# A convolution's output projection: the second token block of its first slot moves behind the first block's last slot

## The diff under test

In the tensor program alone, the second half (token block 1) of `conv_out0` is taken from its place right behind the first half and put behind the first half of `conv_out3`, ahead of the second half of `conv_out1`. `t_slot` did both halves of a slot. The orders of ScalarE and VectorE and all their waits are as before.

```diff
     pe.wait_ge(sig("split_lo"), SPLIT["conv0"])
-    t_slot("conv_out0", 0, xs_b, 0, True)
+    t_half("conv_out0", 0, xs_b, 0, 0, True, False)
     pe.wait_ge(sig("split_lo"), SPLIT["conv1"])
     t_half("conv_out1", 0, xs_b, 2, 0, False, False)
     pe.wait_ge(sig("split_lo"), SPLIT["conv2"])
     t_half("conv_out2", 0, xs_b, 4, 0, False, False)
     pe.wait_ge(sig("split_lo"), SPLIT["conv3"])
     t_half("conv_out3", 0, xs_b, 6, 0, False, True)
+    t_half("conv_out0", 0, xs_b, 0, 1, True, False)
     t_half("conv_out1", 0, xs_b, 2, 1, False, False)
     t_half("conv_out2", 0, xs_b, 4, 1, False, False)
     pe.wait_ge(sig("normed"), 5)
```

## The computation

```python
def short_conv_mixer(h, w_in, conv_w, w_out):
    gb, gc, v = jnp.split(h @ w_in, 3, axis=-1)
    u = gc * v
    conv = lax.conv_general_dilated(u, conv_w[:, None, :], ...)   # depthwise, causal, width 3
    return (gb * conv) @ w_out
...
        x = layer_norm(DEEPNORM_ALPHA * x + g1[:, None, :] * y, ln1_g[l], ln1_b[l])
        h = modulate(x, sh2, sc2)
        y = swiglu(h, ffn_w_gate[l], ffn_w_up[l], ffn_w_down[l])
```

## Baseline

| | |
|---|---|
| time, median of 3 runs | 947.96 us (946.98 to 957.7) |
| profiled execution: its own time, its span | 952.75 us, 951.5 us |
| TensorE matmul busy | 902.6 us, 95% of the span |
| VectorE, ScalarE busy | 739.4 us (78%), 487.6 us (51%) |
| 402 to 436 us, around the change: TensorE busy, granted clock | 29.71 of 34 us, 0.95 |
| 470 to 600 us, the feed-forward behind it: TensorE busy, granted clock | 128.68 of 130 us, 1.00 |

### Its profile

How to read it: one execution, slowest core, us unless ns; L and a number is a source line. 1 busy time by engine, 2 the same in 40 slices (tenths; PEclk the granted TensorE clock), 3 DMA queues, 4 the chain that set the end, 5 groups by cost and what they waited for, 6 DMA issues and landing times.

```text
span 951.5 us, 12887 instructions
## 1 busy us (share of the span) xinstructions
PE 902.6 (95%) x5152; PEld 775.7 (82%) x5152; DVE 739.4 (78%) x997; ACT 487.6 (51%) x651; POOL 72.9 (8%) x152
## 2 busy tenths in 40 slices
PE   5899988999999999998999999999999899999996
PEld 4889878888888898878888888788876788888885
DVE  5577766988877789977998977889888788675555
ACT  5686545444544644544444544576465454454451
POOL 5000001000000010001000000030000101000000
PEclk9989998999999999999999999999999999999998
DMA  6635647888885578555888886356553886556421
GB/s 237 253 135 195 247 157 259 318 326 301 323 312 199 221 289 324 208 184 232 329 319 311 321 333 223 133 182 225 206 208 128 314 315 243 193 192 228 177 89 45
DMA packets 33548, 224.44 MB, mean 236 GB/s; under 512 B 4225, under 2 KB 4753, under 8 KB 7505
## 3 DMA queue, kind: packets, MB, share of 16 engines
q1 hardware_dynamic: 22208, 155.33, 43.2%
q0 software_dynamic: 10960, 67.92, 20.0%
q10 hardware_dynamic: 320, 0.37, 0.1%
HBM read 222.54 MB, written 1.06 MB: 235 GB/s over the span
## 4 chain that ended last, share of the span: by engine, by line
PE 77%; DVE 10%; ACT 7%; issue 3%; DMA 2%; POOL 1%; SPq 0%; ACTq 0%; DVEq 0%
PE ps L385 26%; PE ps L415 25%; PE ps L384 11%; PE ps L401 3%; ACT hi L785 3%; DVE lo L1210 3%; DMA landing<-in_weights 2%; PE ps L437 2%; PE ps L387 2%; PE ps L403 2%; PE ps L481 1%; DVE landing L1287 1%; PE ps L472 1%; PE ps L497 1%; PE ps L464 1%
## 5 line engine op out<-in xcount | busy, mean ns | idle before, releaser
L1210 DVE TENSOR_TENSOR lo<-landing,hi 128x2048 fp32r<-128x2048 f32 x136 | 308.7, 2286 | 40.1 <-ACT hi L785 39.9
L385 PE MATMUL ps<-xs_a,hi 128*128 128x512 f32 x816 | 282.8, 396 | 2.5 <-DVE lo L1210 2.5
L785 ACT ACTIVATE hi<-landing 128x2048 fp32r<-128x2048 f32 x136 | 256.7, 1907 | 13.7 <-DMA landing<-in_weights 13.7
L384 PE MATMUL ps<-xs_a,lo 128*128 128x256 f32 x714 | 199.1, 279 | 0.0
L385 PEld LDWEIGHTS ps<-xs_a,hi 128*128 128x128 f32 x816 | 147.6, 188 | 32.4 <-issue 4.2
L384 PEld LDWEIGHTS ps<-xs_a,lo 128*128 128x128 f32 x714 | 134.6, 189 | 4.6
L415 PE MATMUL ps<-hi,xs_b 128*128 128x512 f32 x480 | 135.0, 393 | 2.0 <-DVE work L1403 1.2
L1287 DVE SCALAR_TENSOR_TENSOR landing<-landing,work 128x1024 f32<-128x1024 f32 x112 | 132.4, 1219 | 4.3 <-DMA landing<-in_ada 4.3
L385 PE MATMUL ps<-xs_b,hi 128*128 128x512 f32 x368 | 127.8, 397 | 1.4 <-DVE lo L1210 1.4
L415 PEld LDWEIGHTS ps<-hi,xs_b 128*128 128x128 f32 x480 | 89.8, 189 | 21.6 <-DVE work L1403 1.8
L384 PE MATMUL ps<-xs_b,lo 128*128 128x256 f32 x322 | 89.8, 279 | 0.0
(11 more groups left out here) (264 smaller groups left out, 1234.0 us busy)
## 6 DMA issues: line engine op xcount, KB each, us to landing
landing<-in_weights SPq DMA_DIRECT2D x146, 1024.0 KB, 5.7
landing<-in_ada POOLq DMA_DIRECT2D x56, 1024.0 KB, 5.1
work<-gate_rows POOLq DMA_DIRECT2D x4, 512.0 KB, 4.1
work<-in_ln_g POOLq DMA_DIRECT2D x4, 512.0 KB, 5.0
work<-in_ln_b POOLq DMA_DIRECT2D x4, 512.0 KB, 7.0
x_res<-in_x SPq DMA_DIRECT2D x2, 512.0 KB, 4.7
work<-in_moba_bias POOLq DMA_DIRECT2D x1, 1024.0 KB, 5.1
out<-x_res SPq DMA_DIRECT2D x4, 256.0 KB, 2.1
```

The costliest lines, as they stand in the source:

```text
L384: pe.matmul(out[:, 0:S], lo[:, h, w], xs[:, k, 0, :], start=False, stop=False)
L385: last = pe.matmul(out, hi[:, h, w], xs[:, k, :, :].rearrange("p a n -> p (a n)"), start=(k == 0), stop=(k == KB - 1))
L785: act.activation(c.hi[:, n % NHL, :], c.raw[:, place, :], ACT.Copy).then_inc(sig("w_hi"), 1)
L1210: dve.tensor_tensor(c.lo[:, h, :], c.raw[:, place, :], c.hi[:, h, :].bitcast(F32), ALU.subtract).then_inc(sig("w_lo"), 1)
```

## Forecast, written ahead of the run

The prediction took TensorE to set the pace, its idle time around the convolution's output ending on VectorE. It summed 947.96 + 6.3 (later norm) + 0.7 (lowered clock) = 955.0 us, range 950.5 to 959.0.

## Measured

The edit cost 0.91% of the run time.

The changed kernel takes 959.56 us (median of 20 runs), the kernel before, run beside it, 950.59 us: the ratio is 1.0091, with a 95% interval of 1.0074 to 1.0108. It is slower by about 8.6 us by the ratio; the two medians are 8.97 us apart. Runs of one and the same kernel spread by some 10 us together with their mean granted clock: in the 29 runs of the kernel before that stood beside the experiments, from 946.74 us at 0.990 to 957.3 us at 0.977.

What follows compares the result with a forecast made beforehand.

Steps and rivals of the forecast that it cites:

- The price of the lowered clock: TensorE's longer pause before the block 0 transpose may cost a further 0.7 us, an estimate from a granted clock of 0.95.
- The start of the sum: Time of the kernel before, 947.96 us, to which the forecast added its losses.
- Block 0 is not ready earlier: Output projection: last slot's first half still starts at about 413.3, TensorE waits 2.5 us longer, block 0 ready at about 416.6.
- The norm comes 6.3 us later: Block 0's norm behind the first gate slot: first VectorE instruction 7.3 us later, about 1.0 us regained from earlier half-slot copy.
- The feed-forward behind gives nothing back: Feed-forward after the norm: almost no TensorE waits there that could give the delay back.
- The way to almost no loss: Before the transpose: late gate slot does not delay the norm, moved half fills TensorE's 1.63 us wait; 948.7 us, no separate chance.

## Looking back

### Why the prediction was wrong, though its mechanism held

The main cause of the slowdown is that the moved half (token block 1 of the first output slot) keeps a weight buffer longer, and that ScalarE and VectorE, which work in fixed orders, then keep the layer norm of block 0 waiting. The gate slot of the feed-forward reuses the buffer of the first output slot. Its high part began at 419.35 us, 9.87 us after ScalarE had nothing else to do, its low part at 421.30 us, and only then did VectorE begin the norm, at 423.86 us, although block 0's sums had been ready some 7 us earlier. TensorE, which needs the normed block for its next transpose, paused 5.18 us for it instead of 1.63 us. With the norm put ahead of the gate slot on ScalarE and VectorE, and TensorE's order left as changed, the kernel took 953.13 us beside 951.81 us before, and the pause before the transpose vanished. With nothing moved and only the gate slot's high part held back, it took 957.49 us.

The prediction had this mechanism and came out 4.6 us short, 955.0 us against 959.56 us. The step that failed is the size of two terms of its sum. The price of the lowered clock was put at 0.7 us and is 4.5 us in the trace. The start of the sum, a median of three runs, was 2.6 us too low, an accident of so few runs. Below, "the stretch" is the time from the first matmul of the output projection to TensorE's second transpose (block 1) behind it: 32.83 us in the kernel before, 43.55 us in the changed kernel.

Point by point:

- *Block 0 is not ready earlier, since the last slot's low part sets when its first half can start.* Right: TensorE waits 2.69 us there, where it had waited some 0.3 us; 2.5 us more were forecast.
- *The norm comes 6.3 us later.* Right, at full clock. With TensorE's pauses filled by matmuls whose result nobody reads, which kept the clock up, the transpose started 27.38 us behind the first output matmul (425.16 - 397.78), against 21.12 us in the kernel before (423.67 - 402.55): 6.26 us later. In the changed kernel as it is, it is 7.82 us (28.94 against 21.12).
- *The longer pause costs 0.7 us of lowered clock.* This term was mis-sized. Behind the first pause ten matmuls take 3.94 us (411.95 to 415.89) instead of 2.27 us, by the pace of the kernel before (six in 1.36 us). Behind the second pause the transposes take 1.62 us instead of 0.85 us, and the last half slot 4.90 us (431.49 to 436.39) instead of 2.84 us (424.52 to 427.36). This is 1.7 + 0.8 + 2.1 = 4.5 us in the trace. Filling both pauses made the same stretch 4.33 us shorter, and 3.89 us shorter in a second pair of traces. The forecast counted the clock behind one of the pauses only, and pointed for it to a mean of 0.95 over 34 us, without a working. That mean hid the price: in the kernel before the clock is 1.00 from 402 to 430 us and 0.76 from 430 to 437 us, behind a pause of 2.63 us, where 28 matmuls take 4.92 us; the same number of the same shape takes 3.71 us at full clock. One such pause thus cost 1.2 us already in the kernel before:

```profile
430.62 4.92 PE L401 MATMUL ps<-xs_a,hi 128*128 128x256 f32 x28 [2.63 <-DVE xs_a L1243]
```

In the changed kernel the granted clock behind the two pauses was 0.57 and 0.58, so nearly the lower of its two levels, 1.2 GHz, against 2.4 GHz at 1.00. The Trainium skill's page "TensorE: Matmul & The Clock Gate", in its section "Wait — 56ns, not 53.3ns?", gives 426.7 ns from start to start for 512 columns at 1.2 GHz; the trace agrees, with 1.71 us for four (433.34 to 435.05). For the full clock the same section of the Trainium skill gives 215.7 ns; the trace shows 227 ns, six in 1.36 us, and the measurement decides.
- *The start of the sum, 947.96 us.* It was a median of three runs; twenty runs beside the changed kernel gave 950.59 us. That alone is 2.6 us of the 4.6 us by which 959.56 us lies above the forecast of 955.0 us. In the difference, 7.0 us were forecast and 8.97 us (by the medians) or about 8.6 us (by the ratio, 0.0091 of 950.59) measured.
- *The feed-forward behind gives nothing back.* It holds in the traces: from the second transpose to the end the kernel before takes 516.1 us (951.5 - 435.38), the changed kernel 516.2 us (960.7 - 444.48).
- *The way to almost no loss (0.7 us), the moved half merely filling the wait before the transpose.* It needed the norm to be free of the gate slot. With both engines reordered for that, the stretch was 2.48 us longer than before, since the pause ahead of the last output slot and its lowered clock stay; the ratio of 1.001 (0.9979 to 1.004) can't tell this from no loss.

Open: the stretch is 10.3 to 10.7 us longer in two traces, the time about 8.6 us (7.0 to 10.3 by the interval). The forecast difference of 7.0 us lies at the lower end of that interval, so the times alone barely tell it from the measured one; a second set of runs gave 10.8 us by its ratio (7.6 to 14.0), and the fastest runs, 946.74 us of the kernel before and 956.81 us of the change, are 10.1 us apart. There is one trace of the kernel before, so it can't be told how far its stretch varies. The gain of some 4 us from filled pauses did not show in the medians (960.91 us beside 961.07 us); in both traces with filled pauses a lowered clock 300 us later took 2.9 us of it. So the clock's price is shown for the stretch, not for the whole run.

### What to carry to other kernels

Before work is moved behind other work on one engine, look up what its end releases: here a buffer count that the next weight slot waits for, and what stands behind that slot in the fixed orders of the other engines. Where a late item and an urgent one share an engine with a fixed order, the urgent one has to stand first. Here that took the loss from about 8.6 us to 1.3 us (953.13 beside 951.81 us), while in the kernel before, where nothing was late, the same reordering gained nothing (955.38 us). A pause of TensorE is to be priced by the matmuls right behind a pause of like length in the same trace, not by a mean clock over the whole surroundings; and the price is a range, since pauses of one length did not always cost it here (the rows below).

### What the runs showed of the hardware beyond that

Behind a pause of 2.69 us in the changed kernel the next matmuls ran at the lower clock (0.57 from 412 to 416 us; ten of them in 3.94 us). The pause of 1.63 us in the kernel before was followed by full clock (eight transposes in 0.85 us from start to start). The length alone does not decide it. At the start of the last feed-forward the changed kernel ran on at 1.00 (765 to 775 us) behind a pause of 2.42 us, and so did the kernel with the norm put ahead of the gate slot behind one of 2.71 us. With filled pauses the one of 2.41 us at the same place was followed by slow matmuls, 28 of them in 5.82 us against 3.71 us. These are the rows, of the changed kernel, of the kernel with the norm first and of the kernel with filled pauses, TensorE's timeline:

```profile
764.82 3.71 PE L401 MATMUL ps<-xs_b,hi 128*128 128x256 f32 x28 [2.42 <-DVE xs_b L1244]
```

```profile
756.31 3.71 PE L401 MATMUL ps<-xs_b,hi 128*128 128x256 f32 x28 [2.71 <-DVE xs_b L1244]
```

```profile
760.84 5.82 PE L401 MATMUL ps<-xs_b,hi 128*128 128x256 f32 x28 [2.41 <-DVE xs_b L1252]
```

What else decides it, the runs do not show.
